# Input LayerNorm's scale and shift applied per channel on transposed chunks, with the state-space parameter chain divided between GpSimd and VectorE

### What does this kernel compute?

```python
h = layer_norm(x, ln_in_g, ln_in_b)          # (x - mean) * rstd * g + b
z = h @ w_in[i]                              # q, k, v, u (S5 input), gates
# S5: dt = exp(log_dt); mag = exp(lr*dt)
# ab = mag * (cos(li*dt), sin(li*dt)); f = (ab - 1) / lambda; bb = f * b
# y_ssm = scan over the sequence with powers of ab, inputs bb @ u
mix = mixer(h, w_in[i], ...)                 # attention + S5, gated, @ w_mix_out
h = layer_norm(alpha * h + mix, ln1_g[i], ln1_b[i])
# then a per-layer embedding, a mixture of experts and a last layer_norm
```

### What was edited?

The rows of g and b are loaded as 32 x 128, transposed once and used as per-partition scale and bias in ScalarE's copy of each transposed chunk into `h0_full`; VectorE casts and subtracts chunk by chunk. The first block's matmuls run in step with these chunks. The stored `h0_d` is without g and b, which are applied to `res` before the output projection's results are added. The angles, sine, cosine and reciprocal move from GpSimd to VectorE, which does them before the statistics; the low parts of the first slabs stand between the pieces of GpSimd's chain; the power table `pow_up` moves to VectorE and the squarings `lev` to GpSimd. The loads are reordered.

```diff
 
-            load_x(0)
-            load_x(1)
-            sp.dma_start(g_in[:, :], vecs[0:1, :].rearrange('a d -> (a d)').partition_broadcast(P)).then_inc(ln_in_landed, 16)
-            sp.dma_start(b_ln_in[:, :], vecs[1:2, :].rearrange('a d -> (a d)').partition_broadcast(P)).then_inc(ln_in_landed, 16)
-            load_x(2)
-            load_x(3)
+            for t in range(TT):
+                load_x(t)
+            sp.dma_start(gb_rows[:, :], vecs[0:2, :].rearrange("a (c p) -> (a c) p", p=P)).then_inc(gb_landed, 16)
+            load_slab(0, 0)
             sp.dma_start(b_raw[:, :, :, :], b_in).then_inc(b_landed, 16)
+            load_slab(1, 1)
             sp.dma_start(d_bc[:, :], d_skip.partition_broadcast(2 * GCH)).then_inc(b_landed, 16)
-            load_slab(0, 0)
-            load_slab(1, 1)
...
-            with sp.Fori(AT_OUT // 2, AT_Q // 2 - 2) as j:
+            for s in range(2):
+                load_slab(AT_OUT + s, s)
+
+            sp.wait_ge(merged, DC + 1)
+            sp.dma_start(g_in[:, :], row(0)).then_inc(ln_in_landed, 16)
+            sp.dma_start(b_ln_in[:, :], row(1)).then_inc(ln_in_landed, 16)
+            with sp.Fori(AT_OUT // 2 + 1, AT_Q // 2 - 2) as j:
                 for s in range(2):
...
-            sp.wait_ge(merged, DC + 1)
+            sp.wait_ge(h_ready, TT)
...
-            pool.tensor_tensor(R("u"), R("lr"), R("lr"), ALU.mult)
-            pool.tensor_tensor(R("w"), R("li"), R("li"), ALU.mult)
-            pool.drain()
-            pool.tensor_tensor(R("den"), R("u"), R("w"), ALU.add).then_inc(den_ready, 1)
             pool.wait_ge(dt_ready, 1)
             pool.tensor_tensor(R("x"), R("lr"), R("dt"), ALU.mult)
-            pool.tensor_tensor(R("th"), R("li"), R("dt"), ALU.mult)
             pool.drain()
 
...
-            pool.tensor_scalar(R("k"), R("th"), 1 / (2 * np.pi), ROUND, ALU.mult, ALU.add)
-            pool.drain()
-            pool.tensor_scalar(R("k"), R("k"), -ROUND, None, ALU.add)
-            pool.drain()
-            for part in (TWO_PI_1, TWO_PI_2, TWO_PI_3):
-                scalar_then(R("th"), R("k"), -part, R("th"), ALU.mult, ALU.add)
-                pool.drain()
-            pool.tensor_scalar(R("th"), R("th"), -PI_F32, PI_F32, ALU.max, ALU.min)
-            pool.drain()
-
...
-                pool.tensor_scalar(R("sn"), R("u"), 2.0, None, ALU.mult)
-                pool.drain()
-
...
+            low_part(0, 0)
+
+            pool.wait_ge(angles_made, 1)
             pool.tensor_scalar(R("u"), R("em"), 1.0, None, ALU.add)
...
+            pool.sem_inc(steps_made, 1)
             pool.tensor_tensor(R("nr"), R("nr"), R("v"), ALU.add)
...
+            low_part(0, 1)
             pool.wait_ge(b_landed, 32)
             cmul(pool, bb[:, 0], bb[:, 1], f_wide, [b_raw[:, 0], b_raw[:, 1]], half_t1, half_t2)
...
-            low_part(0, 0)
-
-            pool.memset(pow_up[:, 0, :, 0:1], 1.0)
-            pool.memset(pow_up[:, 1, :, 0:1], 0.0)
-            pool.tensor_copy(pow_up[:, 0, :, 1], R("ar"))
-            pool.tensor_copy(pow_up[:, 1, :, 1], R("ai"))
+            pool.sem_inc(bb_made, 1)
+            low_part(1, 0)
+
+            pool.wait_ge(pow_made, 1)
+            pool.tensor_copy(lev[:, :, :, 0:1], pow_up[:, :, :, LC:LC + 1])
             pool.drain()
-            for lo, n in ((1, 1), (2, 2), (4, 4)):
-                by = [pow_up[:, ri, :, lo:lo + 1].to_broadcast([P, QN, n]) for ri in range(2)]
-                ta, tb = (z[:, 0:QN * n].rearrange("p (q n) -> p q n", n=n) for z in (t1, t2))
-                cmul(pool, pow_up[:, 0, :, lo + 1:lo + n + 1], pow_up[:, 1, :, lo + 1:lo + n + 1],
-                     [pow_up[:, ri, :, 1:n + 1] for ri in range(2)], by, ta, tb)
-            pool.sem_inc(prm_ready, 1)
+            for k in range(5):
+                a = [lev[:, ri, :, k] for ri in range(2)]
+                cmul(pool, lev[:, 0, :, k + 1], lev[:, 1, :, k + 1], a, a, lev_t[:, 0, :], lev_t[:, 1, :])
+            pool.sem_inc(lev_made, 1)
+            low_part(1, 1)
...
-            low_part(0, 1)
-            low_parts(1, AT_Q // 2)
+            low_parts(2, AT_Q // 2)
...
+
+            def first_hi(slot, half):
+                act.wait_ge(raw_landed[slot], 16)
+                part = slice(half * HALF, (half + 1) * HALF)
+                act.activation(whi[slot][:, part], raw[slot][:, part], copy).then_inc(hi_made, 1)
+
             for t in range(TT):
                 std_of(0, t)
-                normalise(xt, 0, t)
-
-            act.wait_ge(raw_landed[0], 16)
-            for half in range(2):
-                part = slice(half * HALF, (half + 1) * HALF)
-                act.activation(whi[0][:, part], raw[0][:, part], copy).then_inc(hi_made, 1)
-            turned_hi(h0_hi, 0)
+                act.wait_ge(rstd_ready, t + 1)
+                for part in (slice(0, D),) if t < TD else (slice(512 * n, 512 * (n + 1)) for n in range(4)):
+                    act.activation(xt[:, t, part], xt[:, t, part], ACT.Identity, bias=shift[:, t:t + 1],
+                                   scale=rstd[:, t:t + 1]).then_inc(x_normed, 1)
+                if t == 0:
+                    act.wait_ge(gb_turned, 1)
+                    act.activation(gb_cols[:, :], ps[0][:, 0:2 * DC], copy).then_inc(gb_made, 1)
+                if t == 1:
+                    for half in range(2):
+                        first_hi(0, half)
+            act.wait_ge(gb_made, 1)
+            for c in range(DC):
+
+                act.wait_ge(x_turned, c + 1)
+                if c >= FULLS:
+                    act.wait_ge(h0_made, c - FULLS + 1)
+                act.activation(h0_full[c % FULLS][:, :], ps[1 + c % TURN_BANKS][:, :], ACT.Identity,
+                               bias=gb_cols[:, DC + c:DC + c + 1], scale=gb_cols[:, c:c + 1]).then_inc(full_made, 1)
+                if c in (5, 9):
+                    first_hi(1, c // 9)
+            act.wait_ge(x_normed, TD + 4)
             for t in range(TT):
-                act.wait_ge(h_ready, t + 1)
                 act.dma_start(h0_d[t], xt[:, t, :]).then_inc(h0_stored, 16)
...
+                if not begins:
+                    split_next(0)
+                wait_block(0)
+
+                act.wait_ge(bb_made, 1)
...
+                act.wait_ge(h0_stored, 16 * TT)
...
-            turn(xt, 0)
-            with pe.Fori(0, HEADS) as i:
+            def turn_x(t, c):
+
+                pe.wait_ge(x_normed, t + 1 if t < TD else TD + 1 + c // 4)
+                return pe.transpose(ps[1 + c % TURN_BANKS][:, t * P:(t + 1) * P], xt[:, t, c * P:(c + 1) * P],
+                                    ident[:, :])
+
+            def first_block():
+                for c in range(DC):
+                    if c % 8 == 0:
+                        pe.wait_ge(lo_made, c // 8 + 4)
+                    cols = slice(c * P, (c + 1) * P)
+                    pe.wait_ge(h0_made, c + 1)
+                    pe.matmul(ps_p[0][:, :], whi[0][:, cols], h0_hi[:, c, :], start=c == 0, stop=False)
+                    pe.matmul(ps_p[0][:, :], whi[0][:, cols], h0_lo[:, c, :], start=False, stop=False)
+                    last = pe.matmul(ps_p[0][:, :], wlo[0][:, cols], h0_hi[:, c, :], start=False, stop=c == DC - 1)
+                    if c + TURN_BANKS < DC:
+
+                        pe.wait_ge(full_made, c + 1)
+                        for t in range(TT):
+                            turn = turn_x(t, c + TURN_BANKS)
+                        turn.then_inc(x_turned, 1)
+                last.then_inc(blk_done, 1)
+
+            pe.wait_ge(ident_made, 1)
+            pe.wait_ge(gb_landed, 16)
+            pe.transpose(ps[0][:, 0:2 * DC], gb_rows[:, :], ident[0:2 * DC, 0:2 * DC]).then_inc(gb_turned, 1)
+            for t in range(TT):
+                for c in range(TURN_BANKS):
+                    last = turn_x(t, c)
+                    if t == TD:
+                        last.then_inc(x_turned, 1)
+            pe.wait_ge(gb_made, 1)
+            first_block()
+
+            def head(i, follows):
                 def blk(b):
-                    block_of(ps_p[b % 2], b % 2, 8 * i + b, h0_hi, h0_lo, turned_ready(0) if b == 0 else None)
+                    block_of(ps_p[b % 2], b % 2, 8 * i + b, h0_hi, h0_lo)
 
                 def scores(t):
                     if t >= 2:
...
-                blk(0)
                 blk(1)
...
+                if follows:
+                    blk(8)
+
+            with pe.Fori(0, HEADS - 1) as i:
+                head(i, True)
+            head(HEADS - 1, False)
...
+            dve.wait_ge(prm_landed, 16 * 4)
+            tt(sq_r, lr, lr, ALU.mult)
+            tt(sq_i, li, li, ALU.mult)
+            dve.wait_ge(dt_ready, 1)
+            tt(th, li, dt, ALU.mult)
+            dve.drain()
+            tt(den, sq_r, sq_i, ALU.add)
+            ts(k, th, 1 / (2 * np.pi), ROUND, ALU.mult, ALU.add)
+            dve.drain()
+            dve.reciprocal(den, den)
+            ts(k, k, -ROUND, None, ALU.add)
+            dve.drain()
```

(185 more changed lines are left out.)

2 lines of the change are left out of this document (removed).

### What did one profiled run look like?

One profiled execution on the slowest core, in us unless ns is written; L12 is line 12 of the kernel. 1 busy time (PEld: TensorE's weight loads), 2 busy tenths in 40 slices (PEclk: granted clock), 3 DMA queues, 4 the chain that ended last, 5 costly groups with the idle time before them and its releaser, 6 DMA issues.

```text
span 4267.1 us, 53325 instructions
## 1 busy us (share of the span) xinstructions
PE 4138.7 (97%) x18873; PEld 3420.2 (80%) x18873; DVE 2245.6 (53%) x3067; ACT 1245.4 (29%) x1648; POOL 1775.2 (42%) x910
## 2 busy tenths in 40 slices
PE   3999999999999999999999999999999999999998
PEld 2888888878886887788888888888887888888886
DVE  6555555556414579755555310000007888888888
ACT  2232232342224223223333222222222333333332
POOL 6343343434443444344444444444444343443432
PEclk8999999999999999999999999999999999999999
DMA  4444444433432222467777766653337877878775
GB/s 181 142 148 150 159 145 151 153 123 143 162 133 79 89 89 88 144 223 243 244 243 242 244 243 246 214 190 123 123 130 293 317 292 308 319 286 320 305 304 197
DMA packets 339768, 846.02 MB, mean 198 GB/s; under 512 B 141160, under 2 KB 186216, under 8 KB 270472
## 3 DMA queue, kind: packets, MB, share of 16 engines
q1 hardware_dynamic: 116840, 521.76, 33.5%
q10 hardware_dynamic: 200352, 189.36, 13.7%
q0 software_dynamic: 22528, 134.30, 7.9%
HBM read 765.05 MB, written 215.54 MB: 230 GB/s over the span
## 4 chain that ended last, share of the span: by engine, by line
PE 85%; DVE 6%; issue 3%; DVEq 3%; POOLq 1%; DMA 0%; POOL 0%; ACT 0%; ACTq 0%
PE bank L1073 18%; PE bank L1075 17%; PE bank L1074 17%; PE bank L1321 8%; PE bank L1322 8%; PE bank L1323 8%; PE bank L1210 2%; PE bank L1212 2%; PE bank L1211 2%; PE bank L1284 1%; DVEq L1672 1%; DVE top_i L1591 1%; DVE top_i L1581 1%; DVE res L1336 1%; DVE top_v L1578 0%
## 5 line engine op out<-in xcount | busy, mean ns | idle before, releaser
L653 POOL TENSOR_TENSOR wlo<-raw,whi 128x1024 fp32r<-128x1024 f32 x520 | 1312.6, 2545 | 1738.6 <-ACT whi L985 805.1
L1073 PE MATMUL bank<-h_hi,whi 128*128 128x512 f32 x3584 | 1408.7, 393 | 24.2 <-POOL wlo L653 21.7
L1074 PE MATMUL bank<-h_lo,whi 128*128 128x512 f32 x3584 | 1398.5, 390 | 0.0
L1075 PE MATMUL bank<-h_hi,wlo 128*128 128x512 f32 x3584 | 1398.0, 390 | 0.0
L1073 PEld LDWEIGHTS bank<-h_hi,whi 128*128 128x128 f32 x3584 | 675.3, 188 | 163.9 <-POOL wlo L653 22.5
L1075 PEld LDWEIGHTS bank<-h_hi,wlo 128*128 128x128 f32 x3584 | 674.7, 188 | 142.2
L1074 PEld LDWEIGHTS bank<-h_lo,whi 128*128 128x128 f32 x3584 | 675.6, 188 | 136.3
L1336 DVE TENSOR_TENSOR wlo<-raw,whi 128x2048 fp32r<-128x2048 f32 x128 | 292.8, 2288 | 670.7 <-ACT whi L985 652.7
L1321 PE MATMUL bank<-whi,ew_hi 128*128 128x512 f32 x1536 | 599.6, 390 | 12.6 <-DVE wlo L1336 12.6
L1323 PE MATMUL bank<-whi,ew_lo 128*128 128x512 f32 x1536 | 599.1, 390 | 0.0
L1322 PE MATMUL bank<-wlo,ew_hi 128*128 128x512 f32 x1536 | 599.1, 390 | 0.0
(11 more groups left out here) (286 smaller groups left out, 3788.6 us busy)
## 6 DMA issues: line engine op xcount, KB each, us to landing
raw<-in_weights SPq DMA_DIRECT2D x388, 1024.0 KB
v_rows_d<-in_weights ACTq DMA_DIRECT2D x96, 1024.0 KB, 6.5
v_rows_d<-in_weights SPq DMA_DIRECT2D x32, 1024.0 KB, 7.1
act_d<-mt ACTq DMA_DIRECT2D x128, 192.0 KB, 2.7
pick_d<-gate_st ACTq DMA_DIRECT2D x24, 1024.0 KB, 6.8
act_in<-act_d SPq DMA_DIRECT2D x32, 768.0 KB, 7.9
gate_in<-pick_d SPq DMA_DIRECT2D x32, 768.0 KB, 10.0
gate_d<-g_out ACTq DMA_DIRECT2D x32, 256.0 KB, 2.0
```

The lines of the kernel that those rows point to most:

```text
L653: pool.tensor_tensor(wlo[slot][:, part], raw[slot][:, part], whi[slot][:, part].bitcast(F32), ALU.subtract).then_inc(lo_made, 1)
L1073: pe.matmul(bank[:, :], whi[slot][:, cols], rhs_hi[:, c, :], start=c == 0, stop=False)
L1074: pe.matmul(bank[:, :], whi[slot][:, cols], rhs_lo[:, c, :], start=False, stop=False)
L1075: last = pe.matmul(bank[:, :], wlo[slot][:, cols], rhs_hi[:, c, :], start=False, stop=c == DC - 1)
```

### How long did it take before?

| | before |
|---|---|
| profiled execution | 4268.84 us |
| its span | 4267.1 us |
| PE busy | 4138.7 us (97%) |
| VectorE busy | 2245.6 us (53%) |
| GpSimd busy | 1775.2 us (42%) |
| mean granted TensorE clock of the core | 0.988 |
| VectorE, one cast of 512 columns (`m_hi`, at 1129.16 us) | 0.43 us |
| VectorE, one subtraction of 512 columns (`m_lo`, at 1129.73 us) | 0.69 us |
| third block begins (chain of work, `PE bank L1073`) | 113.25 us |
| first use of `res` on VectorE (L1565) | 1149.8 us |

### What happened to the run time?

New time over old: 0.9955, so close to no change.

The kernel after takes 4249.59 us (median of five runs, 4247.56 to 4252.47) against 4269.0 us before (also the median of five, 4267.02 to 4269.19): a ratio of 0.9955 with a 95% interval of 0.9941 to 0.997, 19.4 us faster. The profiled execution has a span of 4248.8 us, 18.3 us shorter than before.

The account below looks back on a forecast made before the run. The prediction took the start of TensorE's steady work to bound the kernel: 4269 us, less 34 us for an earlier `f_tab`, plus 4 us of stall at the residual, gives 4239 us, range 4227 to 4252 us.

Parts of the forecast that it names:

- TensorE's two waits: Opening, kernel before: TensorE waits 21.7 us for the first low part of a weight slab and 14.4 us for `f_tab`.
- GpSimd's exponential would end near 22 us and slab 0's low part near 28 us: Opening, GpSimd's chain: exponential part ends near 22 us, from 30.14 us before; slab 0's low part near 28 us.
- The angles ahead of the statistics: Opening, VectorE: pays about 3 us for the angles, then nothing for g and b.
- The last tile would be normalised near 28 us: Input LayerNorm on VectorE: last tile normalised near 28 us, after about 3 us for the angles.
- The chunk loop would end near 52 us and the first block near 55 us: Opening: sixteen chunks at 1.3 to 1.5 us each, TensorE at low clock; loop ends near 52 us, block near 55.
- The power tables would take 10 us, the head's tables 10.3 us and the wait for `f_tab` 8 us: Behind the first block: these times give `f_tab` near 73 to 75 us; steady work begins about 34 us earlier.
- The residual would give back 4 us: Output projection: eight operations on `res`, 18 to 24 us, make VectorE ready near 1170 to 1175 us; 4 us stall allowed.
- busy without a break once past the opening: TensorE after the opening: busy without a break, so what counts is when its steady work begins.
- The feared case: Opening and projection: VectorE and GpSimd hold each other up, `f_tab` near 100 us, 15 us stall, about 4276 us; slower: 0.03.

### Why was the prediction right in direction and too high in its gain?

**The main cause is the parameter chain.** The kernel before with the new chain alone took 4248.2 us against 4267.8 us; the new LayerNorm alone, with the old chain, took 4268.3 us: it began the output projection 9.1 us sooner than the kernel before and left it only 2.1 us sooner, as the residual gets its g and b there. Before, GpSimd ran the exponential, the sines, the factors and the `bb` product one after another until 66.7 us and only then made the low part of slab 0. TensorE stood 21.7 us for it. VectorE stood 28.3 us for the power table that GpSimd made last, and its nine copies of it then took 10.2 us beside GpSimd's low parts, so the tables came at 107.7 us. With the chain divided and slab 0's low part put between its pieces, that low part is ready at 27.0 us, the copies take 1.6 us, and `f_tab` is there at 81.8 us. How much of this is the earlier low part and how much the division between the engines was not measured. The prediction argued from TensorE's two waits, for slab 0's low part and for `f_tab`, and had this mechanism right. It did not say which half of the change carried it: both together brought TensorE to `f_tab` 25.9 us sooner than before, the chain alone 21.7, the LayerNorm alone 7.8.

**GpSimd's exponential would end near 22 us and slab 0's low part near 28 us: right.** They ended at 21.6 and 27.0 us. The angles ahead of the statistics were put at 3 us and took 3.2 us: the statistics began at 11.48 in place of 8.27 us.

**The last tile would be normalised near 28 us: 3.3 us too early.** It was at 31.3 us. The statistics of the last tile began at 24.64 us: ScalarE did tile 2's square root only after it had rounded slab 0, which cost VectorE a wait of 1.2 us, and a VectorE operation on one column then took 1.13 us beside GpSimd's low part, where the same one takes 0.16 us.

**The chunk loop would end near 52 us and the first block near 55 us: the term that was mis-sized.** They ended at 59.2 and 60.1 us. Of the 7.2 us, 4.0 come from the start, at 32.0 us and not 28 us, and 3.2 from the length, 27.2 us and not 24 us. The forecast put 1.3 to 1.5 us on a chunk, and blamed TensorE's low clock for what is above the VectorE time. That cause was wrong: VectorE never waited in the loop. A chunk takes 1.1 us when GpSimd is silent, 16 of them 17.7 us. Two casts took 2.6 us beside a half low part, which is 4.4 us more in all, and GpSimd's `bb` product stretched the casts and subtractions beside it to 1.3 to 1.6 us, an estimated 5 us in all. With that product replaced by zeros the loop ended 4.1 us sooner and `f_tab` came 4.0 us sooner. The Trainium skill, "SBUF — State Buffer", section "Who interferes with whom", says that VectorE in a two-port mode, which casts can enter, contends with GpSimd, that whichever issues first has the shared port pair for its whole instruction, and that the other blocks fully meanwhile. The trace agrees for the cast: the 0.43 us cast took 2.60 us beside a GpSimd operation of 2.42 us that had begun 0.10 us before it.

**The power tables would take 10 us, the head's tables 10.3 us and the wait for `f_tab` 8 us: near.** The power tables took 12.0 us (59.2 to 71.2), two multiplications of 2.5 us beside the next low part among them, the head's tables 10.6 us, and the wait was 10.7 us. So `f_tab` came at 81.8 us and not at 73 to 75 us, and the lead of TensorE over the kernel before was 25.9 us there and 27.9 us at the output projection, not 34 us.

**The residual would give back 4 us: the output projection gave back 6.7 us, and 2.9 us more went later.** The forecast put the eight operations that apply g and b to the residual at 18 to 24 us and took the stall to be TensorE's wait for them. They took 30.8 us, but TensorE's direct wait for them was only 1.0 us. The larger stall is one that the forecast's sum left out: TensorE waited 3.6 us for a weight slab's low part, and behind that wait its granted clock was 0.79 for 8 us, an estimated 1.7 us. The low part was late for two reasons. The loads of g and b, 2 MB next to the residual's 4 MB, put the next weight slab behind them. VectorE's long operations stretched GpSimd's low parts from 2.4 to 4.1 us per half. Without the operations the output projection lost 2.7 us in place of 6.7 us, and without operations and loads nothing. The kernel's time was 4249.4 and 4249.6 us with both, 4245.1 us without the operations and 4242.2 us without both.

The later 2.9 us, in the gate projections, appeared in both profiles of the kernel after. The forecast took TensorE to be busy without a break once past the opening, and put nothing on this stage. But TensorE waits for VectorE there: 14.8 us for `emb_add` before, 19.2 us after. From the end of the query projections to the end of the gate projections the lead over the kernel before fell by 3.1 us, and by 0.2 us when the operations on the residual were left out. Yet these operations are not the cause by themselves: the new LayerNorm alone and the kernel without the `bb` product keep them, and lost 0.8 and 0.5 us there. What makes the difference was not shown.

**The sum.** 27.9 - 6.7 - 2.9 = 18.3 us, the difference of the two spans; the medians differ by 19.4 us. Forecast was 34 - 4 = 30 us. The result lies near the slow end of the range, and neither of the two terms was of the size forecast. The feared case, `f_tab` near 100 us and 15 us of stall, did not come.

### What carries over to other kernels?

Where one engine has both a long serial chain and the piece that starts the matmuls, consider putting the piece first as soon as its input is there and dividing the chain, and price this alone: here the two together gave all that the whole change gave. Work moved out of the opening is not free later: look at what its loads queue ahead of and which engine its long operations hold up, since the 7 us lost at the residual were mostly not the waits for the residual itself. Where VectorE's casts, or its operations with two inputs, run beside GpSimd's subtractions and products, add their times together instead of taking the longer. VectorE's statistics are an exception that the trace shows: those of one tile took 2.46 us beside a low part and 2.47 us elsewhere.

### What did the runs show of the hardware that was not expected?

Small operations are held up too: a VectorE operation on 128 x 1 took 1.13 us beside a GpSimd subtraction of 128 x 1024, and 0.16 us alone. Two streams of mixed operations do not only block one another once: the six operations of the `bb` product took 1.23 to 1.54 us (1.06 to 1.26 us alone, in the kernel before) and the three casts beside them 1.28 to 1.50 us (0.42 us alone), so the two streams ran nearly in turn. An operation that only writes held a cast too: GpSimd's filling of `bb` with zeros, 0.97 us.

The granted clock of TensorE fell within the first block. In the kernel after, the window from 37 to 46 us has a mean of 0.98, near the 2.4 GHz level, and that from 46 to 58 us has 0.57, near the 1.2 GHz level. TensorE had just waited 2.59 us for one chunk, and waited again for the next ones, 0.54 to 1.01 us each. In the kernel without the `bb` product it had a wait of 2.17 us at the same place and no listed wait behind it, and the windows from 37 to 67 us all show 1.00.

The time of a later stage changed with what went before it. The same gate projections cost 3.1 us of lead in the kernel after, 0.2 us without the residual's operations and 0.5 us without the `bb` product; the cause stays open. In the same 15 us behind the embedding (1345 to 1360 us in the kernel before), with 12.6 us of TensorE work in each kernel, the granted clock was 0.89 before and after, and 1.00 in the kernel without the `bb` product and in that with the new LayerNorm alone. These two won 1.6 us there, and 15 x 0.11 is 1.65 us.
